# A step's result turned by four transposing DMAs instead of TensorE, norm weights multiplied in by GpSimd

## The edit

For the 64 prompt steps, the four TensorE transposes, their wait, and ScalarE's four scaled copies are gone. The sync engine issues four DMAs with `transpose=True`, SBUF to SBUF, from `yln` straight into `yTb`, and the spill of `yTb` waits for their landing. The norm weights, which lie along the features, are now broadcast over the partitions (`hmB`, loaded once per head) and multiplied into the output gate by GpSimd: one more tensor_tensor per step. The `c` = 0 tile keeps TensorE's transposes and ScalarE's copies. VectorE's next write to a `yln` buffer waits for the DMAs that read it.

```diff
 # TensorE, per step
-            if c > 1:
-                y_transpose(h, c - 1)
 # ScalarE, per step
-            if c > 1:
-                y_out_T(h, c - 1)
 # VectorE, y_norm
             if CH(h, c) > 2:
-                if c > 2:
-                    e.wait_ge(pe_tp, tp_done(("y", h, c - 2)))
-                else:
-                    e.wait_ge(pe_tp, tp_done(("y", h - 1, c + 14)))
+                e.wait_ge(yT_in[c % 2], 64 * ((CH(h, c) - 1) // 2))
 # GpSimd, per step
+            if c == 1:
+                e.wait_ge(hm_in, 16 * (h + 1))
             e.wait_ge(act_pj, pj_read(("o", h, c)))
-            e.tensor_scalar(out=to[:, :], in0=to[:, :], scalar1=1.0, scalar2=None, op0=ALU.add).then_inc(*own.up())
+            e.tensor_scalar(out=to[:, :], in0=to[:, :], scalar1=1.0, scalar2=0.5, op0=ALU.add, op1=ALU.mult).then_inc(*own.up())
             e.wait_ge(own.sem, own.n)
+            e.tensor_tensor(out=to[:, :], in0=to[:, :], in1=hmB[:, :], op=ALU.mult).then_inc(pool_hm, 1)
+            e.wait_ge(pool_hm, CH(h, c))
 # sync engine
+        def head_norm(h):
+            if h > 0:
+                e.wait_ge(pool_hm, CH(h - 1, 16))
+            e.dma_start(out=hmB[:], in_=mhg[0:1, 512 * h:512 * h + 512].partition_broadcast(128)).then_inc(hm_in, 16)
+
+        def y_turn(h, c):
+            k = 4 * h + (c - 1) // 4
+            t0 = (c - 1) % 4 * 128
+            if (c - 1) % 4 == 0 and k >= 2:
+                e.wait_ge(ysp_out[k % 2], 16 * (k // 2))
+            e.wait_ge(dve_yln, CH(h, c))
+            for mc in range(4):
+                e.dma_start(out=yTb[k % 2][:, mc, t0:t0 + 128], in_=yln[c % 2][:, mc * 128:(mc + 1) * 128], transpose=True).then_inc(yT_in[c % 2], 16)
+
         def y_spill(h, g):
             k = 4 * h + g
-            e.wait_ge(act_tp, tp_done(("y", h, 4 * g + 4)))
+            for i in range(2):
+                e.wait_ge(yT_in[i], 64 * (CH(h, 4 * g + 4) // 2))
             e.dma_start(out=ysp[g, h], in_=yTb[k % 2][:]).then_inc(ysp_out[k % 2], 16)
 
         def head_out(h):
+            y_turn(h, 16)
             y_spill(h, 3)
...
         for h in range(NH):
             if h > 0:
                 head_out(h - 1)
+            head_norm(h)
             for c in range(1, 17):
+                if c > 1:
+                    y_turn(h, c - 1)
                 if c in (5, 9, 13):
                     y_spill(h, c // 4 - 1)
                 state_out(h, c)
```

More of the change, by code:

```diff
@@ L150, in build @@
     fgb = din("fgb", [1, D])
+    mhg = din("mhg", [1, 4 * HD])
     cfd = din("cf", list(cf_np.shape))
@@ L187, in build @@
     cb = keep("cb_t", [128, HOLE + cb_np.shape[1]], BF16)
+    after_cb = place[0]
+    place[0] = place_cb
+    hmB = keep("hmB", [128, 512])
+    place[0] = after_cb
     vec = keep("vec_t", [128, 64])
@@ L426, in build @@
         if h > 0:
-            tp(("y", h - 1, 16))
             tp(("y", h - 1, 0))
@@ L442, in build @@
             pj(("su", h, c), "D")
-            if c > 1:
-                tp(("y", h, c - 1))
-    tp(("y", NH - 1, 16))
     tp(("y", NH - 1, 0))
@@ L530, in build @@
     xr_in = [sem("xr_in%d" % i) for i in range(2)]
-    ypE_out = sem("ypE_out")
+    yT_in = [sem("yT_in%d" % i) for i in range(2)]
+    ypE_out, hm_in, pool_hm = (sem(n) for n in ("ypE_out", "hm_in", "pool_hm"))
     yp_out = [sem("yp_out%d" % i) for i in range(3)]
@@ L658, in sample_update, with y_transpose @@
                 ins.then_inc(pe_pj if r == 1 else pe_cu, 1)
[L660 to L664, removed]
-            else:
-                e.wait_ge(dve_yln, CH(h, c))
-                src = yln[c % 2]
+        def y_transpose(h):
+            tp_bank(("y", h, 0))
+            e.wait_ge(dve_ylnE, h + 1)
             for mc in range(4):
-                ins = e.transpose(out=TP[:, 512 + mc * 128:640 + mc * 128], in_=src[:, mc * 128:(mc + 1) * 128], identity=identb)
+                ins = e.transpose(out=TP[:, 512 + mc * 128:640 + mc * 128], in_=ylnE[:, mc * 128:(mc + 1) * 128], identity=identb)
             ins.then_inc(pe_tp, 1)
@@ L751, in head_tile_E @@
                 features("q", h, 0, fc)
-            if h > 0:
-                y_transpose(h - 1, 16)
             for fc in range(2, 4):
@@ L756, in head_tile_E @@
             if h > 0:
-                y_transpose(h - 1, 0)
+                y_transpose(h - 1)
             if h == 0:
@@ L921, in first_banks @@
             if dc == 1:
-                y_transpose(NH - 1, 16)
                 e.wait_ge(dve_cu, N_CU * NH)
@@ L932, in last_head @@
             if dc == 1:
-                y_transpose(NH - 1, 0)
+                y_transpose(NH - 1)
         def merge(j, i, g):
@@ L1046, in k_out, with y_out_T @@
             e.activation(out=out[:, :, :], in_=TP[:, 0:512].rearrange("p (c t) -> p c t", c=4), func=AF.Copy).then_inc(act_tp, 1)
[L1048 to L1058, removed]
-            for mc in range(4):
[L1060 to L1064, removed]
+        def y_out_T(h):
+            if h > 0:
+                e.wait_ge(yspE_out, 16 * h)
+            e.wait_ge(pe_tp, tp_done(("y", h, 0)))
+            for mc in range(4):
+                ins = e.activation(out=sixteens(yTE[:, mc, :]), in_=quarters(TP[:, 512 + mc * 128:640 + mc * 128]), func=AF.Copy, scale=hm[:, 4 * h + mc:4 * h + mc + 1])
             ins.then_inc(act_tp, 1)
@@ L1084, in head_tile_E @@
             queries(h, 0, 1)
-            if h > 0:
-                y_out_T(h - 1, 16)
             queries(h, 0, 2)
@@ L1090, in head_tile_E @@
             if h > 0:
-                y_out_T(h - 1, 0)
+                y_out_T(h - 1)
             if h > 0:
@@ L1285, in merge @@
                         if u == 0:
-                            y_out_T(NH - 1, 16)
                             gate_norm_E(NH - 1)
                         if u == 1:
-                            y_out_T(NH - 1, 0)
+                            y_out_T(NH - 1)
         def output(i, t):
@@ L2102, in _core_inputs @@
         "ngb": np.ascontiguousarray(np.asarray(norm_g[0], f).reshape(1, D)),
+        "mhg": np.ascontiguousarray(np.asarray(mh_norm_g[0], f).reshape(1, 4 * HD)),
         "fgb": np.ascontiguousarray(np.asarray(final_g, f).reshape(1, D)),
```

## The program it belongs to

```python
    h, state = mlstm_scan(q, k, v, ig, lf, state)          # 4 heads of 512, chunkwise
    mu = jnp.mean(h, axis=-1, keepdims=True)
    var = jnp.mean(jnp.square(h - mu), axis=-1, keepdims=True)
    h = ((h - mu) * lax.rsqrt(var + EPS)).reshape(B, T, 2048) * mh_norm_g
    y_mlstm = jax.nn.sigmoid(o) * h * jax.nn.silu(z_m)
    u = sigmoid(g_pool) * (y_pool @ w_branch_pool) + sigmoid(g_mlstm) * (y_mlstm @ w_branch_mlstm)
    x_out = x + u @ w_out
```

## Baseline

| | before |
|---|---|
| time, median of 3 (us) | 1435.37 (1434.25 to 1436.82) |
| the profiled execution: time / span of the slowest core (us) | 1437.31 / 1435.7 |
| all cores' spans (us) | 1426.3 to 1435.7 |
| PE / DVE / ACT / POOL busy | 95% / 53% / 47% / 30% |
| first and last cast of a sample state (64 of them) | at 204.2 and 1058.7 us |
| ScalarE's copies of the turned result, x256 | 73.2 us busy |
| GpSimd's product of two 128x512 f32 tiles, mean of one | 1273 ns |

### One profiled run, no edit

The page is one execution under the profiler, slowest core; times in us unless marked ns, Lnnn a source line. Parts: engine busy times, 40 slices in busy tenths (PEclk is TensorE's granted clock), DMA queues, the critical chain, the costliest instruction groups (busy, mean ns, idle before and its releaser), DMA issues.

```text
span 1435.7 us, 27751 instructions; the slowest of 8 cores (1426.3 to 1435.7 us)
## 1 busy us (share of the span) xinstructions
PE 1369.9 (95%) x8348; PEld 650.7 (45%) x8348; DVE 762.9 (53%) x1494; ACT 671.0 (47%) x1285; POOL 434.2 (30%) x399
## 2 busy tenths in 40 slices
PE   4899999999999999999999999999989999999996
PEld 3544454444444444444444444444434445444442
DVE  1696425666664675754665764756662222223435
ACT  3754435565655565655566655665641111112212
POOL 3450013344433444433534442544440000000001
PEclk9999999999999999999999999999999999999998
DMA  9877174767984997984997973997989336726506
GB/s 200 206 112 133 60 163 118 191 155 178 235 213 103 222 208 181 230 197 117 218 208 195 226 204 108 218 206 189 234 198 220 108 97 150 175 90 208 183 16 205
DMA packets 135416, 246.99 MB, mean 172 GB/s; under 512 B 8475, under 2 KB 48411, under 8 KB 135258
## 3 DMA queue, kind: packets, MB, share of 16 engines
q1 hardware_dynamic: 95182, 206.22, 51.5%
q0 software_dynamic: 40096, 39.02, 19.6%
HBM read 190.84 MB, written 94.11 MB: 198 GB/s over the span
## 4 chain that ended last, share of the span: by engine, by line
PE 77%; DMA 10%; DVE 5%; issue 4%; ACT 2%; POOL 1%; SPq 1%; DVEq 0%; POOLq 0%; ACTq 0%
PE PJ L580 26%; PE PJ L596 9%; DMA Css<-sC 5%; PE CU L645 3%; PE NUM L712 3%; PE PJ L962 3%; PE CU L962 3%; PE PJ L912 3%; PE CU L912 2%; PE NUM L912 2%; PE SN L962 2%; DVE Css L1439 2%; PE PJ L949 1%; PE SN L821 1%; DMA ring<-w_in 1%
## 5 line engine op out<-in xcount | busy, mean ns | idle before, releaser
L580 PE MATMUL PJ<-ring,hnT 128*128 128x512 bf16 x2176 | 503.2, 379 | 4.4 <-ACT GE L1041 2.4
L580 PEld LDWEIGHTS PJ<-ring,hnT 128*128 128x128 bf16 x2176 | 203.9, 97 | 242.0 <-issue 9.6
L1426 DVE SCALAR_TENSOR_TENSOR Cst<-Cst,decb,CU 128x512 f32<-128x512 f32 x256 | 179.4, 742 | 1.4 <-issue 0.4
L1116 ACT ACTIVATE Cbf<-Cst,decb 128x512 bf16<-128x512 f32 x256 | 169.4, 711 | 5.2 <-DVE Cst L1424 5.2
L1765 POOL TENSOR_SCALAR to<-to 128x512 f32<-128x512 f32 x64 | 95.6, 1493 | 246.0 <-ACT to L1041 245.9
L1748 POOL CAST Csb<-Css 128x2048 bf16<-128x2048 f32 x64 | 120.9, 1889 | 33.2 <-DMA Css<-sC 33.2
L596 PE MATMUL PJ<-hnT,ring 128*128 128x512 bf16 x576 | 128.5, 379 | 0.0
L1439 DVE SCALAR_TENSOR_TENSOR Css<-Css,decb,NUM 128x512 f32<-128x512 f32 x64 | 47.8, 747 | 116.3 <-PE CU L656 106.7
L1041 ACT ACTIVATE kw<-PJ,wcol 128x512 bf16<-128x512 f32 x64 | 43.9, 686 | 138.3 <-PE PJ L580 138.3
L1449 DVE SCALAR_TENSOR_TENSOR yln<-NUM,st,GR 128x512 bf16<-128x512 f32 x64 | 48.0, 750 | 98.1 <-ACT GR L1163 97.4
L1439 DVE SCALAR_TENSOR_TENSOR Css<-Css,decb,CU 128x512 f32<-128x512 f32 x128 | 89.6, 741 | 0.0
(11 more groups left out here) (313 smaller groups left out, 2130.3 us busy)
## 6 DMA issues: line engine op xcount, KB each, us to landing
Css<-sC SPq DMA_DIRECT2D x64, 1024.0 KB, 10.7
C_s<-Css SPq DMA_DIRECT2D x64, 1024.0 KB, 8.3
ring<-w_in POOLq DMA_DIRECT2D x28, 1024.0 KB, 18.4
yTs<-ysp SPq DMA_DIRECT2D x32, 512.0 KB, 7.1
xt<-xp SPq DMA_DIRECT2D x16, 512.0 KB, 8.4
ysp<-yTb SPq DMA_DIRECT2D x16, 512.0 KB, 5.4
ypS<-ypsp SPq DMA_DIRECT2D x32, 256.0 KB, 6.0
xr<-xp SPq DMA_DIRECT2D x16, 512.0 KB, 5.7
```

The lines of the kernel that those rows point to most:

```text
L580: ins = e.matmul(out=b[:, :], lhsT=hnT[:, kc, c0:c1], rhs=w[:, kc, :], start=(kc == 0), stop=(kc == 7))
L1116: e.activation(out=Cbf[:, dc, :], in_=Cst[h % 2][:, dc, :], func=AF.Copy, scale=decb[:, 4 * c + h:4 * c + h + 1]).then_inc(act_cb, 1)
L1426: e.scalar_tensor_tensor(out=cst[:, dc, :], in0=cst[:, dc, :], scalar=decb[:, 4 * c + h:4 * c + h + 1], in1=CU[dc % 2][:, :], op0=ALU.mult ...
```

## Expected

The prediction took TensorE to set the pace of the 64 steps, with late state loads behind its idle share. It summed 1435.4 - 25.6 (transposes) + 6 (turns) + 8 (spill waits) = 1424 us, range 1404 to 1475.

## Timing with the edit

Change in run time: +1.3%.

| | before | after |
|---|---|---|
| time, median of 4 runs (us) | 1435.8 (1434.3 to 1436.8) | 1455.3 (three runs 1451.4 to 1456.4, one 1521.5) |
| ratio | | 1.0128, 95% interval 1.0103 to 1.0152 |
| the profiled execution: span of the slowest core (us) | 1435.7 | 1454.7 |
| all cores' spans (us) | 1426.3 to 1435.7 | 1427.9 to 1454.7 |
| PE / DVE / ACT / POOL busy | 95% / 53% / 47% / 30% | 92% / 53% / 41% / 32% |

A forecast was written before the change was run, and what follows sets the result against it.

The forecast's parts named there:

- all of it on the path wherever TensorE is full: TensorE, 64 prompt steps: removing four transposes, 0.40 us a step, takes 25.6 us off the time wherever TensorE is full.
- the few per cent that TensorE was not busy: TensorE's missing 3.5% in one stretch: GpSimd's cast waits 33.2 us for the sample state's load, and the matmuls starve.
- the turns in the steps: Sync queue, four DMAs a step: about 1 us of all 16 engines, costing some 6 us in DMA-limited stretches.
- The spill waits: Sync engine, every fourth step: 12 waits for turns before the next state store, 0.7 us on average, 8 us.
- the strongest way to the other side: Turns priced by packets add 2 us or more DMA time per step; late state loads stall TensorE; about 1465 us.
- ScalarE's copies and GpSimd's extra multiplication: Prompt steps: ScalarE loses four copies nothing waited for, GpSimd gains about 1.3 us per step; neither counts.

## Looking back

### Why the prediction was wrong

The prediction said 1424 us, faster: 25.6 us gained from TensorE's four transposes, which take 0.40 us a step, 6 us lost to the turns by DMA, and 8 us lost to the sync engine's waits ahead of the spills. The kernel took 1455.3 us, ratio 1.0128.

**The main cause.** The transposes that were removed had cost next to nothing, and the turns that replaced them hold up the state loads of the steps and the start of the merge stage. With the change but without any turn the kernel took 1434.0 us, and the kernel before takes 1435 to 1437 us: the removal gives about 3 us. With the turns it takes 1455.3 us: the turns cost 21 us. Where they cost it shows by stage, from the traces (us, mean of the eight cores; in brackets the least and the most):

| | 63 steps, from the first write of `yln` to the last | from the last write of `yln` to the end |
|---|---|---|
| kernel before | 835.5 (834.9 to 837.2) | 361.0 (358.1 to 365.0) |
| changed, without turns | 832.7 (832.4 to 834.1) | 359.5 (356.5 to 364.0) |
| changed, plain copies for turns | 833.9 (833.3 to 835.9) | 365.9 (361.9 to 370.5) |
| changed, as it is | 840.0 (833.5 to 847.8) | 366.2 (363.0 to 370.7) |

The turns add 7 us to each of the two stages on the mean. The slowest core sets the time, and on that one the steps alone are 13.9 us longer than without turns.

**The step that failed first: "all of it on the path wherever TensorE is full".** TensorE was 99.6% busy in one stretch, and the prediction read that as: less work for TensorE, less time. The four transposes stood, though, between the sample update, which writes the PSUM bank `NUM`, and the step's own product into the same bank, which must wait until VectorE has read the update out. Once they are gone, TensorE waits there instead, 22.8 us in 64 steps on core 3 against 1.8 us before, and from the sample update to the state update it is 2.47 us in both kernels. With the transposes kept, but moved one place earlier, the kernel before became 13 us slower (1449.2 us, ratio 1.0078, 1.0049 to 1.0108) and the same wait appeared: what they cost depends on the place. A full engine does not prove that this piece of its work is on the path; what stands right behind it, and what that waits for, tells. The prediction also put the few per cent that TensorE was not busy down to late state loads. In the whole kernel before, TensorE waited 1.1 us for the cast state on the slowest core, and its other short waits were for VectorE and ScalarE.

**The term that was too small: the turns in the steps.** The prediction took 1 us of all 16 DMA engines for a step's turns, between 0.47 us by bytes and 4.0 us by packets, and 6 us of loss for it. Over the eight cores, the sync engine's DMA queue took on average 47.4% of the engines' time without turns, 50.9% with plain copies of the same blocks and 56.1% with turns. That is some 130 us of all 16 engines, 2.1 us a step, for the turns, and 0.8 us for the copies; two kernels with almost the same transfers, the one before and the one without turns, differ by 1.5 points, so these are rough. The engines had been 77 to 80% busy in two stretches of the slowest core, and are at 0.89 and 0.94 there now. The loads of the sample states come later, and GpSimd waits for them 102.6 us on the slowest core against 26.0 us on the same core before. Only what is left of that when TensorE needs the state costs time: 9.2 us in 4 waits on this core. The clock adds to it. The longest of these waits was 3.64 us, and in the stretch behind it TensorE's granted clock was 0.50, the level of 1.2 GHz (PE, PEld, DVE, ACT, POOL, clock, DMA share, GB/s):

```profile
767.85 0.62 PE L729 MATMUL SN<-Csb,QM 128*32 128x512 bf16 x4 [3.64 <-POOL Csb L1721]
```

```profile
767.70:771.10 3.40, 2.90 (x18) 1.40 (x20) 3.19 (x7) 0.00 (x0) 3.05 (x4) 0.50 1.09 168
```

Two such stretches of 3.4 us fell into this core's steps and cost 1.7 us each; the kernel before has none there on any core. With the 9.2 us that makes 12.6 us of the 13.9 us by which the steps of this core are longer than without turns (846.4 and 832.5 us). By the Trainium skill (DMA: Bandwidth & Descriptors, Latency and other measured facts), a DMA transpose was measured at 261 GB/s in one kernel; the estimate from that is 0.5 us for a step's 128 KB. The queue's share here went up by about four times as much, and the measurement decides.

**The DMA side, not the sync engine's issuing.** A turn takes 1.23 us to issue, 4.9 us a step, and the sync engine can issue nothing else meanwhile. That looked like a cause, since its waits ahead of the state stores shrank from about 470 us without turns to 105 us with them. It is not the cause. With plain copies the kernel took 1440.8 us, and with copies and five tiny DMAs a step, which fill the sync engine as much as the turns do (5.2 us a step), 1441.6 us. So the 14 us between copies and turns come, by elimination, from the turning on the DMA side; no run gave the DMA engines as much more work without turning. By the Trainium skill (DMA: Bandwidth & Descriptors, Issuing engines are not separate DMA queues), DMAs of all issuing engines run on the same 16 engines, and another issuer saves only issue time; these runs agree that issue time wasn't what mattered, though none issued the turns elsewhere.

**The spill waits** were put at 8 us of loss in all, for the 12 spills inside the heads. The sync engine does wait for the turns to land before a spill, 116.0 us in 15 waits on the slowest core, but it had waited as long for ScalarE's copies before, 129.5 us in 16, so by the traces there was hardly a new wait. A spill that the prediction left out is the one that costs: the last one, behind the last step. On the slowest core its turn took 19.3 us to land behind the loads of the merge stage, the store of the sample rows' result came after it and took 14.2 us, VectorE waited for that store before it read out the merge stage's bank, and TensorE stood still for 5.7 us behind VectorE. The time behind the last step rose from 359.5 us without turns to 366.2 us with them, and with plain copies to 365.9 us, so nearly all that the copies cost (7 us), and about a third of the 21 us that the turns cost, lies here. No run changed this part alone.

**What was right:** the strongest way to the other side named the first part of the price, late state loads in stretches with no room for 2 us of DMA time more a step; it was put at 1465 us. That 1455.3 us lies inside the range of 1404 to 1475 us says little, since the range held both directions. ScalarE's copies and GpSimd's extra multiplication cost and gave nothing that shows: the kernel without turns has the multiplication and not the copies, and is as fast as the one before.

**Left open:** what makes a turned block dearer than a copied one inside the DMA engines; why cores 2 and 3 lost nothing in the steps and cores 4 to 6 some 14 to 15 us; whether up to 4 us belong to the late load of the norm weights (issued ahead of the last turn and spill of the head before, the kernel took 1451.1 us, ratio 1.0085, 1.0057 to 1.0113); and what the gap before `NUM` is worth if it is really closed. Doing the sample update ahead of the projection z, without turns, closed it and opened a larger one: 51.7 us of waits for a projection bank, 1447.2 us.

### What to carry to other kernels

Before counting an engine's removed work as gained time, look at the next instruction on that engine and at what it waits for: if the timeline shows another engine that finishes just as the removed work would, the work was nearly free. Short work between "write a bank" and "write it again" is a good place for work that has to be done somewhere. And work moved to the DMA side has to be priced by the engines' busy share in the stretch where it lands, with a measured price for its kind of transfer; a turn is not a copy. Look also at the last one: a transfer that is hidden in every step is not hidden where the next stage waits for it.

### What was not expected of the hardware

GpSimd's `(x + 1) * 0.5` with both constants took 615 ns for a 128x512 f32 tile, where `x + 1` alone had taken 1493 ns (`L1740` after, against `L1765` before). So the extra multiplication of 1273 ns by the norm weights made GpSimd's work on the gate longer by only 1273 - (1493 - 615) = 395 ns a step. The two lines, before and after; no run looked for the reason:

```profile
L1765 POOL TENSOR_SCALAR to<-to 128x512 f32<-128x512 f32 x64 | 95.6, 1493 | 246.0 <-ACT to L1041 245.9
```

```profile
L1740 POOL TENSOR_SCALAR to<-to 128x512 f32<-128x512 f32 x64 | 39.4, 615 | 195.7 <-ACT to L1033 168.9
```

Turning a 128x128 bf16 block by DMA, SBUF to SBUF, took 1.23 us to issue against 0.585 us for its copy, and beside the loads of this kernel the four of a step took about 2.1 us of all 16 engines' time against about 0.8 us, by the queue's share.
